# Hybrid decoder trunk on eight cores: a rebuilt first layer (projections, attention, output projection) and a larger weight ring

## What was changed

- The RMS norm's row scale is no longer applied to the 512 input rows: `h_hi`, `h_lo` are made from `x` times the gain while `x` arrives. K is normalised by head, where the row scale only enters the epsilon (`e_tok`); V is scaled when it leaves PSUM (`r_tok`); the forget gate is multiplied in plain fp32 from raw `x` ahead of the GLU.
- K and V are multiplied one token tile at a time, with the head norms and turns of a tile beside the matmuls of the next.
- Q and the output projection are plain fp32 matmuls, without any split.
- Scores are plain fp32 matmuls of two heads on row halves 0 to 63 and 64 to 127, with one fp32r matmul for the gate and one for the mask; the values of two heads alternate on column halves. Head gains are applied by ScalarE when it leaves PSUM, and ScalarE also scales the probabilities.
- The four pages of cached K are loaded and turned between K and V.
- `w_lo` is written over the raw weights (`low`), by VectorE alone; a slot is free once its blocks are used. The ring has 7 slots, and four more where buffers of the first layer become free. `w_hi` has 8 slots. Constants are loaded in four parts, without rows that are never read.
- The convolution's taps run over 2x64 columns instead of 158.

```diff
-PAIR_SLOTS = 5
-SPLITS = 6
-AHEAD = 4
+RING, EXTRA = 7, 4
+SLOTS = RING + EXTRA
+SPLITS = 8
+AHEAD = 6
+def slot_of(p):
+    if p < RING:
+        return p
+    early = (0, 1, 2, 3, 4, 5, 6, 0, 1, 2, 7, 8, 9, 10)
+    return early[p - RING] if p < RING + len(early) else slot_of(p - SLOTS)
...
+SPLIT = [b for b in range(BLOCKS) if split_before(b + 1) > split_before(b)]   # K, V, and all from UP0 on
...
             def weights(p):
-                if p >= PAIR_SLOTS:
-                    b = 2 * (p - PAIR_SLOTS) + 1
-                    if b < B_SPLIT:
-                        sp.wait_ge(tile_done, b + 1)
+                before = held_before(p)
+                if before is not None:
+                    b = 2 * before + 1
+                    if b in SPLIT:
+                        sp.wait_ge(w_used, used(b))
                     else:
-                        sp.wait_ge(*lo_made(b - 1))
-                        sp.wait_ge(*lo_made(b))
+                        sp.wait_ge(plain_used, plain_done(b))
+                elif slot_of(p) >= RING + 2:
+                    sp.wait_ge(p_turned, H)
+                elif slot_of(p) >= RING:
+                    sp.wait_ge(w_used, used(B_OUT - 1))
...
+            def plain(b, bank, lhs, k0, skip=False):
+                pe.wait_ge(*raw_in(b))
+                for kk in range(KB):
+                    k = k0 + kk
+                    mm = pe.matmul(ps[:, bank, :], lhs(k), raw(b)[:, G * kk:G * kk + G], start=(k == 0), stop=(k == KT - 1),
+                                   skip_group_check=skip)
+                mm.then_inc(plain_used, 1)
+            def token_tile(b0, t, bank, done):
+                q = slice(P * t, P * t + P)
                 for b in range(b0, b0 + GB):
...
+                        mm = three(ps[:, bank, :], h_hi[:, k, q], h_lo[:, k, q], w_hi[:, hi_slot(b), c], low(b)[:, c],
+                                   k == 0, k == KT - 1)
...
+            token_tile(B_K, 1, BANK_KT[1], kt_done)
+            turn_k(0)
+            token_tile(B_K, 2, BANK_KT[2], kt_done)
+            turn_k(1)
...
+            for n in range(GB):
+                plain(B_Q + n, BANK_KT[4], lambda k: xg[:, k, HIST:HIST + P], KB * n)
+            turn_k(3)
...
+            for n in range(REQ * PAGES):
+                turn_page(n)
+            token_tile(B_V, 0, BANK_VT[0], vt_done)
+            turn_k(QT)
+            token_tile(B_V, 1, BANK_VT[1], vt_done)
+            def scores(pair):
...
+                for n in both:
+                    rows = slice(HD * (n % 2), HD * (n % 2) + HD)
+                    pe.matmul(ps[:, n % 4, :], qn[rows, pair, :], kn[rows, pair, :], start=True, stop=False, skip_group_check=True)
+                for n in both:
+                    pe.matmul(ps[:, n % 4, :], fsel[:, n:n + 1].broadcast_to([P, P]), f_k[:, :], start=False, stop=False,
                               skip_group_check=True)
+                for n in both:
+                    pe.matmul(ps[:, n % 4, C0:S], ident_r[:, :], mask_r[:, :], start=False, stop=True, skip_group_check=True)\
+                      .then_inc(s_done, 1)
+            scores(0)
+            scores(1)
+            token_tile(B_V, 2, BANK_VT[2], vt_done)
+            scores(2)
+            token_tile(B_V, 3, BANK_VT[3], vt_done)
+            scores(3)
...
+            sample_scores()
+            turn_p(0)
+            turn_p(1)
+            channel_sums(lambda c: conv[:, c, :, :].rearrange("p s q -> p (s q)"), 0, c_mean)
+            for pair in range(PAIRS):
+                if pair + 1 < PAIRS:
+                    turn_p(2 * pair + 2)
+                    turn_p(2 * pair + 3)
+                values(pair)
...
+            def out_half(g, half):
+                for n in range(2):
+                    plain(B_OUT + 4 * half + 2 * g + n, BANK_OUT[g], lambda k: merged[:, k, :], 4 * half + KB * n, skip=True)
...
+                act.activation(h_hi[:, k, :], xT[:, k, :], ACT.Copy, scale=column(V_MIX[0] + k)).then_inc(hh_done, 1)
...
-                        dve.tensor_tensor(w_lo[:, (n - B_SPLIT) % SPLITS, :], raw(n), hi, ALU.subtract).then_inc(lo_done, 1)
+                    dve.tensor_tensor(low(n), raw(n), w_hi[:, hi_slot(n), :].bitcast(F32), ALU.subtract).then_inc(lo_done, 1)
...
-            dve.wait_ge(r_done, 1)
-            for k in range(KT):
-                dve.scalar_tensor_tensor(out=xT[:, k, :], in0=xT[:, k, :], scalar=column(V_MIX[0] + k), in1=r_b[:, :],
-                                         op0=ALU.mult, op1=ALU.mult).then_inc(h_done, 1)
```

More of the change, by code:

```diff
@@ L149, in build @@
-        zone_a = where[0]
+        norm = sb("norm", [P, 8])
+        fsel = sb("fsel", [P, H], F32R)
+        KIB = 1024
+        z1 = where[0]
+        merged = sb("merged", [P, KT, P])
+        t_hi = sb("t_hi", [P, KT, P], F32R)
+        t_lo = sb("t_lo", [P, KT, P], F32R)
+        x1 = sb("x1", [P, D])
+        q_tok = sb("q_tok", [P, H * HD], at=z1)
+        fg_sb = sb("fg_sb", [P, S], at=z1 + 2 * KIB)
+        k_tok = sb("k_tok", [P, 2, H * HD], at=z1 + 4 * KIB)
+        k_sq = sb("k_sq", [P, 2, H * HD], at=z1 + 8 * KIB)
@@ L150, in build @@
+        own = sb("own", [RQ, H * HD], at=z1 + 4 * KIB)
+        prob_s = sb("prob_s", [RQ, KS], at=z1 + 6 * KIB)
+        pT_s = sb("pT_s", [P, PAGES + 1, RQ], at=z1 + 8 * KIB)
+        conv_sq = sb("conv_sq", [P, CT, P], at=z1 + 9 * KIB)
+        conv_r = sb("conv_r", [P, P], at=z1 + 11 * KIB)
+        gate = sb("gate", [H, 2, S], at=z1 + 12 * KIB)
+        z2 = where[0]
         xT = sb("xT", [P, KT, S])
-        h_lo = sb("h_lo", [P, KT, S], F32R, at=zone_a)
-        kc = sb("kc", [P, REQ, PAGES, H * HD], at=zone_a)
@@ L165, in build @@
+        z3 = where[0]
+        prob = sb("prob", [P, H, S])
+        where[0], z3_end = z3, where[0]
         xg = sb("xg", [P, KT, TC])
+        z3_glu = where[0]
+        glu_g = sb("glu_g", [P, CT, TC])
+        glu_v = sb("glu_v", [P, CT, TC])
         sq = sb("sq", [P, 2, S])
         sq_sum = sb("sq_sum", [P, S])
+        assert where[0] <= z3_end
+        kc = sb("kc", [P, REQ, PAGES, H * HD], at=z3_glu)
+        where[0] = z3_end
+        homes = [ring_at + 8 * KIB * s for s in range(RING)] + [z2 + 16 * KIB, z2 + 24 * KIB, z3, z3 + 8 * KIB]
@@ L168, in build @@
+        w_raw = [sb(f"w_raw{s}", [P, 2, BW], at=at) for s, at in enumerate(homes)]
+        w_low = [sb(f"w_low{s}", [P, 2, BW], F32R, at=at) for s, at in enumerate(homes)]
+        z4 = where[0]
+        cst = sb("cst", [P, K_N - KEEP])
+        kn = sb("kn", [P, PAIRS, S])
+        kcT = sb("kcT", [P, REQ, PAIRS, NEWC])
+        v_nat = sb("v_nat", [P, QT, H * HD])
+        qn = sb("qn", [P, PAIRS, P])
+        f_k = sb("f_k", [P, S], F32R)
+        r_at = where[0]
         r_b = sb("r_b", [P, S])
-        where[0] = zone_e
@@ L178, in build @@
[L178 to L188, removed]
+        mask_r = sb("mask_r", [P, P], F32R)
@@ L461, in _ @@
-            for j in range(2 * CT):
-                features(B_GLU + j, ps[:, j // 2, 256 * (j % 2):256 * (j % 2) + TC])
-                if j == 1:
-                    pe.wait_ge(filled, 1)
-                    pe.wait_ge(sq_summed, KT)
-                    pe.matmul(ps[:, 7, :], ones[:, :], sq_sum[:, :], start=True, stop=True).then_inc(stat_done, 1)
-            def keys_ready(k, t):
-                pe.wait_ge(hl_done, k + 1)
-                if k == 0 and t == 3:
-                    pe.wait_ge(r_done, 1)
@@ new lines, in token_tile, with glu_tile @@
+                    if t == QT - 1:
+                        mm.then_inc(w_used, 1)
+                if t < QT - 1:
+                    mm.then_inc(done, 1)
+            def glu_tile(j):
+                features(B_GLU + j, ps[:, j // 2, 256 * (j % 2):256 * (j % 2) + TC])
+            pe.wait_ge(wfg_ok, 1)
+            for k in range(KT):
+                pe.wait_ge(x_in[k // 2], 16)
+                strip = slice(32 * (k % 4), 32 * (k % 4) + 32)
+                pe.matmul(ps[strip, 5, :], wfg_g[:, k, :], xT[:, k, :], start=(k < 4), stop=(k >= 4), skip_group_check=True)\
+                  .then_inc(fgs_done, 1)
@@ new lines, in _ @@
+            for j in range(4):
+                glu_tile(j)
+            pe.wait_ge(filled, 1)
+            pe.wait_ge(sq_summed, KT)
+            pe.matmul(ps[:, 7, :], ones[:, :], sq_sum[:, :], start=True, stop=True).then_inc(stat_done, 1)
+            glu_tile(4)
+            glu_tile(5)
+            pe.wait_ge(r_done, 1)
+            for t in range(QT):
+                mm = pe.matmul(ps[:, 4, t:t + 1], r_b[0:1, P * t:P * t + P], ones[0:1, 0:1], start=True, stop=True)
+            mm.then_inc(rt_done, 1)
@@ new lines, in _ @@
+            pe.wait_ge(tok_ok, 1)
+            token_tile(B_K, 0, BANK_KT[0], kt_done)
+            pe.wait_ge(fgs_ok, 1)
+            pe.wait_ge(vec_in, 16)
+            pe.matmul(ps[0:H, 6, :], vec[:, V_STRIP:V_STRIP + H], fg_sb[:, :], start=True, stop=True).then_inc(fg_done, 1)
+            token_tile(B_K, 1, BANK_KT[1], kt_done)
```

(131 more changed lines are left out.)

829 lines of the change are left out of this document (392 added, 437 removed).

## The computation

```python
def ab_project(h, w_in, b_f, q_g, k_g):
    proj = h @ w_in
    a_in, q, k, v, fg = jnp.split(proj, [...], axis=-1)
    q = rms_norm(q.reshape(*lead, H_B, HEAD_DIM), q_g)
    k = rms_norm(k.reshape(*lead, H_B, HEAD_DIM), k_g)
    v = v.reshape(*lead, H_B, HEAD_DIM)
    logf = jax.nn.log_sigmoid(fg + b_f)
    return a_in, q, k, v, logf

# layer 0, for the prompt (the eight sampled requests: the same with a paged cache of K, V and logf)
hp = rms_norm(xp, norm_mix_g[0])
a_in, q, k, v, logf = ab_project(hp, wi, bf, qg, kg)
a_out = silu(layer_norm(depthwise_conv31(glu(a_in))))
att = softmax(q @ k.T * scale + f_q - f_k, causal) @ v        # f = cumsum(logf)
xp = xp + concat(a_out, att) @ wo
xp = xp + square(relu(rms_norm(xp) @ w_ff_up[0])) @ w_ff_down[0]
# layer 1: chunk_spatial_gate, then the same MLP with its own weights
```

## Baseline

| what | value |
|---|---|
| time, median of 3 runs | 418.94 us (417.81 to 419.62) |
| span of the profiled execution, slowest core | 418.5 us (cores 407.3 to 418.5) |
| PE busy | 369.4 us, 88% |
| DVE busy | 332.9 us, 80% |
| ACT busy | 268.9 us, 64% |
| POOL busy | 67.2 us, 16% |
| moved by DMA | 103.99 MB, mean 248 GB/s |
| chain that ended last | PE 43%, DVE 26%, DMA 20%, ACT 7%, issue 3% |

### Profiler output for the unedited kernel

How to read it: one execution, slowest core, us unless ns; L and a number is a source line. 1 busy time by engine, 2 the same in 40 slices (tenths; PEclk the granted TensorE clock), 3 DMA queues, 4 the chain that set the end, 5 groups by cost and what they waited for, 6 DMA issues and landing times.

```text
span 418.5 us, 4885 instructions; the slowest of 8 cores (407.3 to 418.5 us)
## 1 busy us (share of the span) xinstructions
PE 369.4 (88%) x1692; PEld 291.8 (70%) x1692; DVE 332.9 (80%) x506; ACT 268.9 (64%) x379; POOL 67.2 (16%) x51
## 2 busy tenths in 40 slices
PE   0599998498789969997999997969799999999996
PEld 0499884286666638785887786857678788878885
DVE  1549699899999663966887987878988998879884
ACT  2335750612377354976998767678977999977672
POOL 5004989750550000200000000000000000000000
PEclk9999999699989988998999999998899999999999
DMA  7998980160060270899999999999876999999990
GB/s 169 343 336 227 313 282 3 22 223 2 26 201 2 100 252 0 248 258 355 342 351 351 337 343 328 308 335 329 303 289 216 309 317 323 345 345 349 342 390 27
DMA packets 16280, 103.99 MB, mean 248 GB/s; under 512 B 2240, under 2 KB 2632, under 8 KB 4608
## 3 DMA queue, kind: packets, MB, share of 16 engines
q1 hardware_dynamic: 14544, 98.72, 70.7%
q0 software_dynamic: 1552, 4.41, 4.0%
q10 hardware_dynamic: 160, 0.56, 0.3%
HBM read 102.40 MB, written 1.27 MB: 248 GB/s over the span
## 4 chain that ended last, share of the span: by engine, by line
PE 43%; DVE 26%; DMA 20%; ACT 7%; issue 3%; SPq 0%; ACTq 0%; DVEq 0%
DMA w_raw<-in_w 16%; PE ps L420 11%; PE ps L421 11%; PE ps L422 11%; DVE w_lo L962 7%; DVE conv L1026 6%; DMA xT<-in_x 3%; PE ps L415 3%; ACT w_hi L739 2%; PE ps L557 2%; DVE soft L1108 1%; PE ps L680 1%; PE ps L591 1%; DVE prob L1113 1%; PE ps L546 1%
## 5 line engine op out<-in xcount | busy, mean ns | idle before, releaser
L962 DVE TENSOR_TENSOR w_lo<-w_raw,w_hi 128x1024 fp32r<-128x1024 f32 x160 | 186.6, 1221 | 24.6 <-ACT w_hi L739 24.3
L739 ACT ACTIVATE w_hi<-w_raw 128x1024 fp32r<-128x1024 f32 x172 | 171.3, 1052 | 37.7 <-DMA w_raw<-in_w 35.0
L420 PE MATMUL ps<-w_hi,x_hi 128*128 128x512 f32 x128 | 52.6, 411 | 4.3 <-DVE w_lo L962 4.3
L420 PE MATMUL ps<-w_hi,a_hi 128*128 128x512 f32 x128 | 51.4, 401 | 2.3 <-DVE w_lo L962 2.1
L422 PE MATMUL ps<-w_hi,x_lo 128*128 128x512 f32 x128 | 51.3, 401 | 0.0
L421 PE MATMUL ps<-w_lo,x_hi 128*128 128x512 f32 x128 | 51.2, 400 | 0.0
L422 PE MATMUL ps<-w_hi,a_lo 128*128 128x512 f32 x128 | 50.6, 395 | 0.0
L421 PE MATMUL ps<-w_lo,a_hi 128*128 128x512 f32 x128 | 50.6, 395 | 0.0
L420 PE MATMUL ps<-w_hi,h_hi 128*128 128x512 f32 x72 | 29.7, 413 | 7.4 <-POOL w_lo L359 6.0
L420 PE MATMUL ps<-w_hi,t_hi 128*128 128x512 f32 x64 | 27.8, 435 | 9.4 <-DVE w_lo L962 5.6
L415 PE MATMUL ps<-xg,w_raw 128*128 128x158 f32 x128 | 22.8, 344 | 14.9 <-DMA w_raw<-in_w 14.5
(11 more groups left out here) (212 smaller groups left out, 528.8 us busy)
## 6 DMA issues: line engine op xcount, KB each, us to landing
w_raw<-in_w SPq DMA_DIRECT2D x90, 1024.0 KB, 11.1
xT<-in_x SPq DMA_DIRECT2D x4, 512.0 KB, 11.4
cst<-in_cst SPq DMA_DIRECT2D x1, 1377.5 KB, 11.9
x<-in_xt ACTq DMA_DIRECT2D x1, 512.0 KB, 5.5
ws<-in_ws POOLq DMA_DIRECT2D x1, 512.0 KB, 9.0
sgu_g<-in_sgu_g POOLq DMA_DIRECT2D x1, 512.0 KB, 17.2
sgu_b<-in_sgu_b POOLq DMA_DIRECT2D x1, 512.0 KB, 21.3
out_y<-y SPq DMA_DIRECT2D x2, 256.0 KB, 6.3
```

The costliest lines, as they stand in the source:

```text
L420: pe.matmul(out, hi, to_hi, start=first, stop=False)
L739: act.activation(w_hi[:, (n - B_SPLIT) % SPLITS, :], raw(n), ACT.Copy).then_inc(hi_done, 1)
L962: dve.tensor_tensor(w_lo[:, (n - B_SPLIT) % SPLITS, :], raw(n), hi, ALU.subtract).then_inc(lo_done, 1)
```

## Timing with the edit

Change in run time: -6.8%.

The changed kernel takes 390.86 us (median) beside 419.28 us for the kernel before on the same chip: a ratio of 0.932, with a 95% interval of 0.928 to 0.936. The forecast was 388 us with a range of 374 to 402. Three of the changed kernel's four executions took 390.3 to 391.3 us; the fourth took 431.7 us, with the cores of one die at granted clocks of 0.81 to 0.87, and counts in the median but not in the ratio.

The account below looks back on a forecast made before the run. The prediction saw TensorE and VectorE handing work back and forth up to the first MLP, then transfers near full with TensorE nearly full beside them; 150 us plus 238 us gave 388 us, range 374 to 402.

Parts of the forecast that it names:

- 150 us for the start of the first MLP: First part, up to the first MLP: built from TensorE's work plus a few us of waits, 19 us earlier than before.
- 238 us for the rest: Second part, from the first MLP on: 249 us before, 238 forecast, with 213 us of TensorE's block work as floor.
- VectorE bounded the first part while the transfers rested: First part, 80 to 100 us: VectorE busy 19.7 of 20 us, weight transfers at a share of 0.35.
- plain fp32 for Q and the output projection costs TensorE 6 us more: Q and output projection: 72 fp32r matmuls (17 us) become 24 plain products (about 23 us).
- K begins at 40 us: First part: K's start forecast at 40 us, against 38 before.
- Their terms: First part, TensorE's work: K and V 45 us, Q and output projection together 23, scores 8.
- the tail: End of the first part: 29 us as before, with a few us of waits counted for the part.
- the 11.3 us in which TensorE waited for split weights: Second part: the ring of 11 pairs, filled while the first layer ends, should take most of this wait away.
- What could have made it slower: First part: VectorE's K and V splits delay tiles; held raw slots starve the second part; 425 us, slower given 0.04.

## Looking back

### Why the prediction was right in its sum, and which step of it failed

The forecast was 150 us for the start of the first MLP plus 238 us for the rest, 388 us. The profile has 151.9 and 237.6 us, and the median is 390.9. Both sums hold. Inside the first one step missed and others offset it, and the second came out right partly by luck.

The main cause of the 28 us has two parts. In the first part of the kernel (17.5 us earlier: 169.4 to 151.9) nearly all of the gain lies between K's first matmul and the last scores, 81.6 us before and 64.7 now. VectorE was busy for 75.3 of the 81.6 us, and the chain that ended last ran almost wholly through it from 50 to 122 us; now it is busy for 49.4 of 64.7, and TensorE, which was idle for 11.1 us there and did 70.5 us of work, is never idle and does 64.7 us of work. Which piece of the change did how much of this was not separated. Two pieces were undone in the changed kernel, and both are needed there. With the norm of the 512 rows put back in front of K, K began 7 us later, the first MLP 11 us later, and the kernel took 401.7 us against 391.9 for the changed kernel run again. With scores and values of one head after the other, instead of two heads alternating on TensorE's two halves, it took 396.4 us, and the first MLP began 6 us later. Neither number is a share of the 17.5 us: the kernel before normalised in front too and began K at 38.5 us, earlier than the changed kernel (41.0). A rival stays open as well: GpSimd no longer makes weight splits beside VectorE. Five VectorE operations of the same shapes took 10.4 us in the kernel before and 2.2 us now, and 6.0 of TensorE's 11.1 idle us were a wait for GpSimd. With GpSimd's splits of K and V put back into the changed kernel only 2 to 3 us were lost, but there VectorE had slack; what they cost in the kernel before, no run shows.

In the second part (11.5 us shorter) it is the lead of the weight stream. With the sixth and later weight pairs of the first MLP withheld until the output projection was done, and all 11 slots kept, the kernel took 404.3 us and the second part 250.9 us, as in the kernel before; the changed kernel needs 237.6 us because 32.1 MB instead of 26.3 MB have arrived when that part begins. Over all runs the length of this part goes with what has arrived at its start: 26.3 and 27.2 MB give 249.1 and 250.9 us, 28.9 and 28.8 MB (a ring of 8 slots) give 241.7 and 244.2, and 31.7 to 32.1 MB give 236.8 to 237.8.

Point by point:

- That VectorE bounded the first part while the transfers rested was right for the chain that ended last, and the trace of the changed kernel has TensorE full and VectorE with slack in K, V and scores. More than half of TensorE's own idle time there was a wait for GpSimd, which the forecast did not name.
- That plain fp32 for Q and the output projection costs TensorE 6 us more was near: a plain product took 0.88 us, not 1.0, so 24 of them are 21 us instead of 23, about 4 us more than the 17 of the split ones. The output projection's stretch is 14.5 us where it was 14.1, because before it ran in part at a granted clock of 0.5 behind a wait for the split of its input, and now starts at full clock.
- That K begins at 40 us (measured 41.0) and that K, V, Q and scores are then TensorE's work back to back was right. Their terms were about 61 us (45, a third of the 23 for Q, and 8) and they took 64.7: the turns of K, Q and the cached pages, 5.0 us of TensorE's time, stood in no term.
- The step that failed is the tail, from the last scores to the output projection: it was counted as 29 us of work as before and a few us of waits, some 34 in all. It measured 31.6 us, made up otherwise. Its work had shrunk from 29.4 us busy to 22.2, mainly because the values of two heads now alternate (9.8 us to 5.3), the products over cached K and its gate take half (5.7 to 3.0) and the cached pages are turned earlier (2.2). Its waits were 9.4 us, and the granted clock fell to 0.78 over it. The two errors and the missing turns cancelled; that the sum came out within 2 us is luck in this respect. The waits come from the change itself: ScalarE stood 8.2 us before a weight transfer whose slot V still held, with the softmax behind it. With these two splits made later the kernel took 380.2 us and the tail 20.95 us at a clock of 1.00.
- That the second part would gain about the 11.3 us in which TensorE waited for split weights was right in size (11.5) and in its reason, that transfers are ahead at its start. The make-up is partly luck: those waits went, but a wait of 6.7 us came in the gating layer, behind six splits of VectorE, so TensorE's idle time fell only by 6.1 us. The other 5.3 us are matmul time, for which the forecast had no term. Part of it is the clock: in the kernel before the granted clock was 0.56 to 0.62 over 3.4 to 4.1 us behind three of its waits (2.0, 3.5 and 2.2 us). Whether the depth of the ring matters apart from the lead is open: 8 slots instead of 11 gave 242 to 244 us, but with a smaller lead too.
- What could have made it slower, VectorE overloaded by K's and V's splits, did not happen: VectorE's busy time up to the first MLP fell from 127.9 to 94 us.

### What to carry to other kernels

Split the kernel into stretches at the points where every engine must meet, and forecast each from the engine that will be full in it; add up every piece of that engine's work, small turns too, and look where it will wait. A stream that is the tightest resource later on is worth feeding early, and its lead is counted in bytes that have arrived when the tight stretch begins. When a buffer is to be held until its use instead of until its split, look in each in-order engine for work on the next buffers that now stands ahead of the critical work: here one such pair of instructions in ScalarE's stream, ahead of the softmax, cost 11 us, and six splits in VectorE's stream ahead of the gated product stand behind a wait of 6.7 us that no run took out. A linear scale that a later norm or an evacuation can take up need not be applied to the operand in front of the matmuls.

### What the runs showed of the hardware that was not expected

VectorE operations with two inputs in SBUF (the on-chip memory of the engines; PSUM is where matmul results are gathered) stretched while GpSimd ran a 128x1024 subtraction. In the kernel before, the gate's difference of 8x512 took 2.88 us while a neighbour that reads PSUM took 0.73:

```profile
82.80 0.73 DVE L1060 TENSOR_SCALAR gate<-ps,vec 8x512 f32<-8x512 f32 x1
83.46 2.26 DVE L1049 TENSOR_TENSOR q_tok<-q_tok,k_r 128x512 f32<-128x512 f32 x1
85.64 2.88 DVE L1064 TENSOR_TENSOR logf<-gate 8x512 f32<-8x512 f32 x1
```

Without GpSimd's work the same difference took 0.67 us, and the operation on 128x512, which now reads PSUM, 0.68. With GpSimd's splits of K and V put back into the changed kernel the gate's scan went from 1.21 to 3.31 us. The Trainium skill lists this contention ("GPSIMD Engine Reference", section Specifications: the SBUF interfaces are shared with VectorE, for operations with two SBUF inputs among others), and the trace agrees.

GpSimd was held up as well. Its third indirect load of the cached gate values took 10.85 us in the kernel before, while VectorE ran 40 taps of the convolution back to back from 59.3 to 71.1 us, and ended at 71.9 us; the load after it took 0.94 us. In the changed kernel's trace no such run of taps stands beside them, and all four loads took 1.0 to 1.1 us. On a second core of the kernel before the same load took 10.88 us beside the same taps. No run changes this alone.

A wait of TensorE cost more than its length. While it waited 7.6 us for the convolution the granted clock fell to 0.50 (1.2 GHz), and it stayed there until about 128 us. The eight small matmuls behind the wait took 2.08 us, and 1.06 us where there was no wait and the clock was 1.00. With ScalarE's two splits made later TensorE's idle time in the tail fell from 9.4 to 1.8 us, by 7.6, and the tail became 10.7 us shorter.
